# Rounded parts for the own tiles of the gate pieces, half of the down pieces and half of the last pieces

### Which function is being tuned?

```python
def rmsnorm(x, g):
    xf = x.astype(jnp.float32)
    y = xf * lax.rsqrt(jnp.mean(xf * xf, axis=-1, keepdims=True) + EPS)
    return (y * g.astype(jnp.float32)).astype(x.dtype)
...
def merge_out(x, y_m, m_o, g_mh, y_f, gates, w_pa, w_pb, w_out):
    ...
    return x + (jax.nn.sigmoid(ga) * a + jax.nn.sigmoid(gb) * b) @ w_out

def ffn_and_ple(x, p, g_ffn, w_gu, w_down, g_ple, w_ple_gate, w_ple_proj):
    gu = rmsnorm(x, g_ffn) @ w_gu
    x = x + (jax.nn.silu(gu[..., :D_FF]) * gu[..., D_FF:]) @ w_down
    gate = jax.nn.sigmoid(rmsnorm(x, g_ple) @ w_ple_gate)
    return x + gate * (p.astype(x.dtype) @ w_ple_proj)
...
def reference(...):
    ...
        mi, fi, gates = project_in(xp, ...)
        hm, c_f, n_f, m_f = mlstm_prompt(mq, mk, mv, mig, mlf)
        yf = fox_prompt(fq, fk, fv, flf)
        xp = merge_out(xp, hm, mo, g_mh[l], yf, gates, w_pa[l], w_pb[l], w_out[l])
        xp = ffn_and_ple(xp, p_prompt[l], g_ffn[l], w_gu[l], w_down[l], g_ple[l], w_ple_gate[l], w_ple_proj[l])
    ...
```

### Which lines change?

All 22 g pieces, the 11 dn pieces of even number and the 4 pg pieces of odd number are now rounded as they come in: ScalarE casts the piece to a high part (float32r), and a subtract makes the low part, on GpSimd for g and pg and on VectorE for dn. Three buffers (NP) hold such pairs. The piece's ring buffer is free for the next load once the low part is made. Their tiles are multiplied by three rounded matmuls in place of one float32 call; for that the 132 own columns of x5g and hid get high and low parts as well (x5h, x5l, hid_h, hid_l). The u pieces and the other dn and pg pieces stay as they were. Buffers and semaphores are declared elsewhere in the diff, and the load of a ring buffer waits for the low part there.

```diff
@@ -131,6 +131,28 @@
 KV_END = UNIT[("mks", 1)]
 EARLY_END = UNIT[("mvs", 1)]
 FK = [PIECES.index(("fk", 0, part)) for part in range(2)]
+
+
+ROUNDED = [n for n, p in enumerate(PIECES) if p[0] == "g" or p[0] == "dn" and p[1] % 2 == 0 or p[0] == "pg" and p[1] % 2 == 1]
+NP = 3
+
+
+def _rounded_after(p):
+    kind, c = PIECES[p]
+    if kind == "g":
+        return UNIT[(("out", KC - 2), ("pj", KC // 2 - 1))[c]] if c < 2 else UNIT["g", c - 2]
+    if kind == "dn":
+        return UNIT["u", NFF - 3 + c // 2] if c <= 4 else UNIT["dn", c * 8 // NFF - 2]
+    return UNIT["dn", KC - 2 + c // 2] if c <= 3 else UNIT["pg", c - 4]
+
+
+ROUNDED_AT = {p: _rounded_after(p) for p in ROUNDED}
+assert sorted(ROUNDED_AT.values()) == list(ROUNDED_AT.values())
+
+
+def low_on_pool(p):
+
+    return PIECES[p][0] in ("g", "pg")
 
 
 def slot(p):
...
@@ -234,6 +258,8 @@
                     at[p] = UNIT[(("fk", 2, 1), ("fk", 3, 0))[PIECES[p][2]]]
             if ORDER[p] > 1:
                 stream.setdefault(at[p], []).append(("split", p))
+    for p in reversed(ROUNDED):
+        stream.setdefault(ROUNDED_AT[p], []).insert(0, ("round", p))
     steps = []
     for k in range(KC):
         steps += [("first", 0)] if k == 0 else []
...
@@ -538,6 +576,13 @@
                 eng.wait_ge(piece_mm, sum(ends_inside(i) for i in range(p + 1)))
             else:
                 eng.wait_ge(unit_mm, LAST_UNIT[p] + 1)
+
+        def low_wait(eng, p):
+
+            if low_on_pool(p):
+                eng.wait_ge(low_pool, sum(low_on_pool(i) for i in ROUNDED if i <= p))
+            else:
+                eng.wait_ge(piece_lo, sum(not low_on_pool(i) for i in ROUNDED if i <= p))
 
         def unit_wait(eng, *name):
 
...
@@ -728,7 +775,11 @@
                     nc.gpsimd.tensor_tensor(acc5[:], acc5[:], sq5[:], ALU.add).then_inc(acc5_done, 1)
 
             for kind, i in STEPS:
-                if kind == "split":
+                if kind == "round" and low_on_pool(i):
+                    n = ROUNDED.index(i)
+                    pool.wait_ge(piece_hi, n + 1)
+                    nc.gpsimd.tensor_tensor(pl[n % NP][:], raw[slot(i)][:, 0:D], ph[n % NP][:].bitcast(F32), ALU.subtract).then_inc(low_pool, 1)
+                elif kind == "split":
                     split(i)
                 elif kind == "later":
                     unit_wait(pool, "mks", 1)
...
@@ -788,6 +839,11 @@
                     own.step(nc.scalar.activation(sums, sums, ACT.Ln, scale=1.0 / n, bias=epsc[0:sums.shape[0]]))
                 for sums, out, done in parts:
                     nc.scalar.activation(out, sums, ACT.Exp, scale=-0.5).then_inc(done, 1)
+
+            def hid_high(n):
+
+                act.wait_ge(hid_done, n + 1)
+                nc.scalar.copy(hid_h[:, n], hid[:, n]).then_inc(hid_h_done, 1)
 
             tables(LOGS)
             act.wait_ge(consts, 1)
...
@@ -812,6 +868,15 @@
                     nc.scalar.activation(xg[:, i], xraw[:, i, PW:], ACT.Identity, scale=gcol[:, i:i + 1]).then_inc(xg_done, 1)
                 elif kind == "split":
                     split(i)
+                elif kind == "round":
+                    n = ROUNDED.index(i)
+                    raw_wait(act, i)
+                    if n >= NP:
+                        used_wait(act, ROUNDED[n - NP])
+                    elif n == 0:
+                        act.wait_ge(val_mm, HF)
+                        act.wait_ge(cprev_mm, 2)
+                    nc.scalar.copy(ph[n % NP][:], raw[slot(i)][:, 0:D]).then_inc(piece_hi, 1)
                 elif kind == "normx":
                     act.wait_ge(sq_sum, KC)
                     nc.scalar.copy(sum_hi[:], sq_acc[:]).then_inc(sum_hi_done, 1)
...
@@ -905,11 +970,16 @@
                         if c == 0:
                             tables(LOGS)
                         nc.scalar.activation(x5g[:, c], xres[:, c], ACT.Identity, scale=gains[:, g:g + 1]).then_inc(x5g_done, 1)
+                        nc.scalar.activation(x5h[:, c], xres[:, c], ACT.Identity, scale=gains[:, g:g + 1]).then_inc(x5h_done, 1)
                     elif what == "g":
                         out_wait(act, "g", c)
                         if c >= 2:
                             act.wait_ge(hid_done, c - 1)
                         nc.scalar.activation(zg[:, c % 2], zg[:, c % 2], ACT.Silu).then_inc(silu_done, 1)
+                        if c:
+                            hid_high(c - 1)
+                    elif (what, c) == ("u", NFF - 1):
+                        hid_high(c)
                     elif what == "pg":
                         out_wait(act, "pg", c)
                         if c >= 2:
...
@@ -1094,6 +1164,9 @@
                     dve.wait_ge(late2_in, 32)
                     nc.vector.tensor_tensor(xres[:, c], cols, xres[:, c], ALU.add).then_inc(unit_out, 1)
                     dve.wait_ge(unit_out, n + 1)
+                    for low in ([c - 1] if c else []) + ([c] if c == KC - 1 else []):
+                        dve.wait_ge(x5h_done, (KC if what == "dn" else 0) + low + 1)
+                        nc.vector.tensor_tensor(x5l[:, low], x5g[:, low], x5h[:, low].bitcast(F32), ALU.subtract).then_inc(x5l_done, 1)
                 elif what == "pj":
                     nc.vector.tensor_copy(pj[:, c], cols).then_inc(unit_out, 1)
                 elif what in ("g", "u"):
...
@@ -1101,6 +1174,10 @@
                     if c >= 2:
                         dve.wait_ge(hid_done, c - 1)
                     nc.vector.tensor_tensor((zg if what == "g" else zu)[:, c % 2], cols, rB5[:], ALU.mult).then_inc(unit_out, 1)
+                    if what == "u" and c:
+                        hid_low(c - 1)
+                        if c == NFF - 1:
+                            hid_low(c)
                 elif what == "pg":
                     dve.wait_ge(r5_done, 2)
                     if c >= 2:
...
@@ -1109,6 +1186,11 @@
                     dve.wait_ge(gate_done, c + 1)
                     own.step(nc.vector.tensor_tensor(zu[:, c % 2], zu[:, c % 2], pj[:, c], ALU.mult))
                     nc.vector.tensor_tensor(yout[:, c], zu[:, c % 2], xres[:, c], ALU.add).then_inc(y_out_done, 1)
+
+            def hid_low(n):
+
+                dve.wait_ge(hid_h_done, n + 1)
+                nc.vector.tensor_tensor(hid_l[:, n], hid[:, n], hid_h[:, n].bitcast(F32), ALU.subtract).then_inc(hid_l_done, 1)
 
             for kind, i in STEPS:
                 if kind == "first":
...
@@ -1121,6 +1203,10 @@
                         dve.wait_ge(w_hi, ORDER[i] + 1)
                         lo, w = (256 if i == FK[0] else 0), width(i)
                         nc.vector.tensor_tensor(wl[ORDER[i] % NW][:, lo:w], raw[slot(i)][:, lo:w], wh[ORDER[i] % NW][:, lo:w].bitcast(F32), ALU.subtract).then_inc(lo_dve, 1)
+                elif kind == "round" and not low_on_pool(i):
+                    n = ROUNDED.index(i)
+                    dve.wait_ge(piece_hi, n + 1)
+                    nc.vector.tensor_tensor(pl[n % NP][:], raw[slot(i)][:, 0:D], ph[n % NP][:].bitcast(F32), ALU.subtract).then_inc(piece_lo, 1)
                 elif kind == "unit":
                     evac(i)
                 elif kind == "normx":
...
@@ -1289,14 +1375,30 @@
 
             done_tiles = {}
 
-            def own_unit(n, tiles, x, ready=None, upto=None):
+            last_rounded = [-1]
+
+            def rounded(p):
+
+                i = ROUNDED.index(p)
+                if i > last_rounded[0]:
+                    low_wait(pe, p)
+                    last_rounded[0] = i
+                return ph[i % NP], pl[i % NP]
+
+            def own_unit(n, tiles, x, ready=None, upto=None, parts=None):
 
                 begin, end = done_tiles.get(n, 0), upto or len(tiles)
                 done_tiles[n] = end
                 for k, (p, first) in list(enumerate(tiles))[begin:end]:
                     if ready:
                         ready(k)
-                    ins = nc.tensor.matmul(bank(n)[:, 0:TO], whole(p)[:, first:first + P], x[:, k], start=k == 0, stop=k == len(tiles) - 1)
+                    if p in ROUNDED_AT:
+                        (hi, lo), (xhi, xlo), last = rounded(p), parts, k == len(tiles) - 1
+                        nc.tensor.matmul(bank(n)[:, 0:TO], hi[:, first:first + P], xhi[:, k], start=k == 0, stop=False)
+                        nc.tensor.matmul(bank(n)[:, 0:TO], lo[:, first:first + P], xhi[:, k], start=False, stop=False)
+                        ins = nc.tensor.matmul(bank(n)[:, 0:TO], hi[:, first:first + P], xlo[:, k], start=False, stop=last)
+                    else:
+                        ins = nc.tensor.matmul(bank(n)[:, 0:TO], whole(p)[:, first:first + P], x[:, k], start=k == 0, stop=k == len(tiles) - 1)
                     if UNITS[n][0] == "dn" and first == D - P and ends_inside(p):
                         ins.then_inc(piece_mm, 1)
                 if end == len(tiles):
...
@@ -1371,14 +1473,14 @@
                     pe.wait_ge(late2_in, 32)
```

(28 more changed lines are left out.)

### What did one profiled run look like?

How to read it: one execution, slowest core, us unless ns; L and a number is a source line. 1 busy time by engine, 2 the same in 40 slices (tenths; PEclk the granted TensorE clock), 3 DMA queues, 4 the chain that set the end, 5 groups by cost and what they waited for, 6 DMA issues and landing times.

```text
span 504.9 us, 9386 instructions; the slowest of 8 cores (501.6 to 504.9 us)
## 1 busy us (share of the span) xinstructions
PE 495.2 (98%) x3996; PEld 476.2 (94%) x3996; DVE 198.9 (39%) x452; ACT 118.4 (23%) x185; POOL 49.5 (10%) x89
## 2 busy tenths in 40 slices
PE   7999999999999999999999999999999999999996
PEld 7999989999999989999899986999999999999996
DVE  2874336555964644444434451334221111100005
ACT  4944335222104223112210111301220000010021
POOL 2000101010100100100003300000401111111210
PEclk9899999999999999999999999999999999999999
DMA  7990222012034522223503999657998988988931
GB/s 205 318 313 10 83 84 83 23 27 79 3 103 109 147 64 62 84 64 80 214 1 117 301 329 358 200 170 252 303 317 293 300 291 290 297 290 285 296 123 45
DMA packets 27545, 88.59 MB, mean 175 GB/s; under 512 B 4688, under 2 KB 6236, under 8 KB 27504
## 3 DMA queue, kind: packets, MB, share of 16 engines
q1 hardware_dynamic: 26928, 85.88, 52.8%
q0 software_dynamic: 576, 2.11, 1.4%
HBM read 84.23 MB, written 1.65 MB: 170 GB/s over the span
## 4 chain that ended last, share of the span: by engine, by line
PE 62%; issue 2%; ACT 1%; DVE 1%; ACTq 0%
PE unit_bank L1299 41%; PE unit_bank L1352 10%; PE small_bank L1483 2%; PE turn_pair L1470 1%; PE small_bank L1493 1%; PE unit_bank L1360 1%; PE turn_pair L1519 1%; ACT lg L862 1%; DVE ry L1194 0%; PE logit_pair L1455 0%; ACT kB L858 0%; PE turn_pair L1541 0%; PE small_bank L1541 0%; PE logit_pair L1461 0%; PE logit_pair L1566 0%
## 5 line engine op out<-in xcount | busy, mean ns | idle before, releaser
L1352 PE MATMUL unit_bank<-wh,xh 128*128 128x256 f32 (+1 forms) x384 | 110.4, 288 | 0.0
L1352 PE MATMUL unit_bank<-wh,xl 128*128 128x256 f32 (+1 forms) x384 | 108.3, 282 | 0.0
L1352 PE MATMUL unit_bank<-wl,xh 128*128 128x256 f32 (+1 forms) x384 | 108.3, 282 | 0.0
L1299 PE MATMUL unit_bank<-x5g,raw 128*128 128x132 f32 x752 | 85.9, 276 | 0.0
L1299 PEld LDWEIGHTS unit_bank<-x5g,raw 128*128 128x128 f32 x752 | 85.2, 190 | 0.0
L1352 PEld LDWEIGHTS unit_bank<-wh,xh 128*128 128x128 f32 x384 | 72.4, 189 | 0.1
L1352 PEld LDWEIGHTS unit_bank<-wl,xh 128*128 128x128 f32 x384 | 72.3, 188 | 0.0
L1352 PEld LDWEIGHTS unit_bank<-wh,xl 128*128 128x128 f32 x384 | 72.3, 188 | 0.0
L1299 PEld LDWEIGHTS unit_bank<-xg,raw 128*128 128x128 f32 x304 | 35.8, 190 | 4.7 <-issue 2.8
L1299 PE MATMUL unit_bank<-xg,raw 128*128 128x132 f32 x304 | 39.4, 282 | 0.0
L1299 PE MATMUL unit_bank<-hid,raw 128*128 128x132 f32 x320 | 36.5, 276 | 0.0
(11 more groups left out here) (339 smaller groups left out, 714.3 us busy)
## 6 DMA issues: line engine op xcount, KB each, us to landing
raw<-in_stream SPq DMA_DIRECT2D x115, 512.0 KB, 5.3
raw_last<-in_stream SPq DMA_DIRECT2D x10, 512.0 KB, 4.7
xraw<-in_xT SPq DMA_DIRECT2D x8, 514.0 KB, 12.3
oraw<-in_stream SPq DMA_DIRECT2D x8, 512.0 KB, 9.2
nF<-scratch_fb SPq DMA_DIRECT2D x8, 512.0 KB, 3.6
raw<-in_w_fg SPq DMA_DIRECT2D x2, 544.0 KB, 3.4
kA<-kA SPq DMA_DIRECT2D x4, 256.0 KB, 2.9
kB<-kB SPq DMA_DIRECT2D x4, 224.0 KB, 2.7
```

Of the source, the lines that this page charges most:

```text
L1299: ins = nc.tensor.matmul(bank(n)[:, 0:TO], whole(p)[:, first:first + P], x[:, k], start=k == 0, stop=k == len(tiles) - 1)
L1352: ins = nc.tensor.matmul(bank(n)[:, 0:w], s, m[:, cols], start=k == 0 and j == 0, stop=k == KC - 1 and j == 2)
```

### How fast was the old version?

| | before |
|---|---|
| median time | 504.57 us |
| profiled execution: its own time | 506.69 us |
| profiled execution: span of the slowest core | 504.9 us |
| TensorE matmul busy | 495.2 us, 98% |
| TensorE weight loads busy | 476.2 us, 94% |
| VectorE / ScalarE / GpSimd busy | 198.9 / 118.4 / 49.5 us |
| granted TensorE clock, over the span | 0.997 |
| DMA, 350 to 370 us | engines 99% busy, 306 GB/s |
| a 128x1024 cast to fp32r on ScalarE | 1041 ns |
| a low part of 128x1024 on VectorE / GpSimd | 1601 / 2434 ns |

### What did the forecast say?

The prediction took TensorE, bound by weight loads in the changed tiles, to set the time from 330 us on: 504.6 us plus 34.6 us for 296 tiles made 539.2 us, range 531 to 547 us.

### Faster or slower?

The edit cost 7.5% of the run time.

The changed kernel takes 541.97 us (median of 4 runs, 541.54 to 543.45) beside 504.81 us for the kernel before in the same comparison. The ratio is 1.0746, with a 95% interval of 1.0718 to 1.0774: 37.2 us slower. One of the four executions of the kernel before was a slow one of 542.27 us; the ratio leaves it out, and the median of the other three is 504.57 us.

A forecast was written before the change was run, and what follows sets the result against it.

The forecast's parts named there:

- That TensorE alone sets the time from 330 us on: From 330 us to the end, TensorE is never idle and loads arrive ahead of their use.
- That the rounded load is as long as the float32 one and binds: Changed tiles on TensorE: a load lasts 189 ns rounded, 190 ns float32, and binds a rounded 132-column matmul at 0.113 us.
- The price of the changed tiles: On TensorE, 296 tiles take 0.339 us each instead of 0.222 us: 34.6 us more, all on the path.
- That the casts and low parts lie off the path and have room: Casts on ScalarE (about 1.0 us), low parts on VectorE (1.6 us) or GpSimd (2.4 us) fit a 4.5 us pair.
- The way to a faster kernel that was held possible: Rounded loads follow faster, columns bind at about 0.065 us a matmul: 8 us less, 497 us; chance of faster 0.10.

### Why the forecast of 539.2 us held

The main cause of the 37.2 us is the weight load. A tile of 128 x 128 weights was one float32 call, two instructions with a load each; from parts it is three matmuls with three loads, and a load of 128 columns takes much the same time either way: 0.111 us from one to the next with rounded weights, 0.113 us with float32 weights and only 8 moving columns. The three matmuls alone, with hardly any parts made, took 537.15 us beside 505.62 us: 31.5 of the 37.2 us. With half of the weight columns in the rounded matmuls the step from one matmul to the next fell from 0.111 to 0.062 us; with half of the moving columns it stayed at 0.11 us and the kernel at 543.0 us.

The forecast lies 2.8 us below the result, and part of that closeness is luck: the weight loads were put 2.0 us too high (34.6 us for 32.6), while waits of 2.9 us and about 1.7 us of clock, both taken as nothing, went the other way.

Point by point:

- That TensorE alone sets the time from 330 us on: held. In the kernel before it waited for nothing there until its last matmul ended at 501 us, 4 us before the end, and the 296 added matmuls moved the end.
- That the rounded load is as long as the float32 one and binds: held, 192 ns a row and 0.111 us a step after, against 189 ns and 0.113 us in the forecast. The Trainium skill, "TensorE: Matmul & The Clock Gate", section "LDWEIGHTS (loading the stationary operand)", puts a weight load at its columns divided by 1.2, in ns. By that page 128 columns are an estimated 107 ns, and the 0.111 us of the trace is 4 ns above it; 64 columns are an estimated 53 ns, and the 0.062 us measured with them is 9 ns above it.
- The price of the changed tiles, 0.339 us each instead of 0.222 us and 34.6 us for 296 of them, was somewhat too large. The step was put at 0.113 us, from float32 loads with hardly anything moving, where it is 0.111 us; and a float32 tile costs 0.225 us (16 of them, a gate and an up unit, took 3.60 us), not 0.222. The changed tiles cost 0.110 us more each (a gate and an up unit together, 8 of whose 16 tiles are changed, took 4.48 us, 0.88 us more), 32.6 us in all.
- That the casts and low parts lie off the path and have room: wrong at both ends of the stretch, right in the bulk. Ahead of the first gate unit TensorE waited 2.1 us for a pj copy: a subtract on VectorE ahead of that copy lasted 2.44 us instead of 0.30 us, beside a 2.4 us low part on GpSimd. At the last but one of the rounded pieces, 11 us before the end, TensorE waited 0.8 us for the low part itself. Rounding the first piece two units earlier cut the 2.1 us to 0.3 us and the kernel to 539.4 us; the 0.8 us stayed. The forecast set each engine's time for a piece against TensorE's time for a pair, and not what one engine holds up on the other. In the long stretch of gate and up units the claim held. The parts are made there in a ring: hid on GpSimd, its high part and the cast of a coming gate piece on ScalarE, that piece's low part on GpSimd, the next hid. Where it alone sets the pace, with the parts made and float32 tiles multiplied, it goes round in 4.19 us; in the changed kernel TensorE needs 4.48 us for its pair of units, and with hardly any parts made the pace was the same 4.48 us.
- 32.6 us of loads and 2.9 us of waits are 35.5 us of the 37.2 us. The remaining 1.7 us fit the clock. In the profiled execution the slowest core had a granted clock of 0.95 from 356 to 366 us and 0.88 from 366 to 376 us (means between the levels of 1.2 and 2.4 GHz). That is 0.5 + 1.2 = 1.7 us of full clock missing on that core (span 540.0 us, the others 536.7 to 538.1 us). In each of the four executions the slowest core had a mean granted clock of 0.996 or 0.997. What brings the dip isn't shown: TensorE stood still for 2.1 us just there, but so it did on another core that stayed at 1.00.
- The way to a faster kernel that was held possible, rounded loads that follow faster, 0.065 us a matmul and 497 us: the price is near what a matmul costs with a shorter load (0.062 us measured with 64 weight columns), but cheap matmuls alone would not have brought the 497 us. The making of the parts has a pace of its own, 4.19 us a pair of units, above the 3.60 us of the kernel before. With the parts made and float32 tiles multiplied the kernel took 522.3 us, 17 us more than before; with the matmuls of the gate and the last units at 0.062 us TensorE waited 14.5 us for low parts and the kernel took 531.8 us. So the change has two limits side by side, and either one alone makes it slower. They do not add up: 31.5 and 17 us measured alone, 37.2 us together.

### What carries over to other kernels?

Count weight loads before columns: when the moving operand is short (132 columns here), splitting one float32 product into three rounded ones trades two weight loads for three, and the cheaper columns bring nothing. By this account the same split can pay only where the moving side outlasts the load; no run here tested that. And judge work that is "off the path" by the ring that it closes through engines that work in order, not by its share of busy time: with half of the weight columns GpSimd was busy for 66% of the stretch of gate and up units (13.2 of 20 us), and the ring through it set the pace of 4.17 us a pair.

### What did the runs show of the hardware?

- Two VectorE subtracts of 128x132 with both inputs in SBUF took 2.85 us (the first 2.44 us) beside a GpSimd subtract of 2.37 us, 0.30 us each elsewhere. The 22 subtracts that make the low parts of hid took 2074 ns on the mean in the changed kernel, where most of them meet such a GpSimd subtract, and 318 ns with the parts made but float32 tiles multiplied, where they come ahead of it. In that kernel a VectorE operation that reads one input from PSUM was not held: 0.30 us at 416.28, in the middle of a GpSimd subtract from 415.88 to 418.28. The Trainium skill, "SBUF — State Buffer", section "SBUF: two separate sides", says that a VectorE operation with two SBUF inputs and a GpSimd operation that reads SBUF exclude each other for a whole instruction; by that rule the held subtract waits out the other's 2.4 us, and the traces agree.
- With 64 rounded weight columns and 132 moving ones the step is 0.062 us, near half of the 0.111 us for 128 weight columns. What binds at 64 no run separates. In the kernel before, rounded matmuls of 128 weight and 256 moving columns follow each other in 0.118 us (15 steps from 170.74 to 172.51 us); 132 columns would be 0.061 us in proportion, an estimate, which points to the moving columns.
